# A hybrid decoder step on one core: a first norm that runs tile by tile on rows already landed, a swapped compression, a first turn of its own, a head norm summed by heads

### What does this kernel compute?

```python
def compress_blocks(rows, w1, pe, w2):
    ...
    pre = jnp.einsum('pd,pde->e', pe, w1)
    for i in range(r):
        pre = pre + jnp.einsum('bcpgd,pde->bcge', ch[:, i:i + nc], w1[i * CMP_STRIDE:(i + 1) * CMP_STRIDE])
    return jnp.einsum('bcge,ef->bcgf', jax.nn.silu(pre), w2)
...
    mod = jax.nn.silu(c) @ lp['w_ada'] + lp['b_ada']
    h = rmsnorm(x, lp['norm1']) * (1.0 + sc1) + sh1
    proj = h @ lp['w_in']
...
    gates = jax.nn.sigmoid(proj[..., GATE_OFF:IN_WIDTH].astype(jnp.float32)).reshape(B, T, 3, G, HPG, 1)
...
    mu = jnp.mean(y, axis=-1, keepdims=True)
    var = jnp.mean(jnp.square(y - mu), axis=-1, keepdims=True)
    y = ((y - mu) * lax.rsqrt(var + GN_EPS)).reshape(B, T, RWKV_WIDTH) * lp['ln_x_w'] + lp['ln_x_b']
    return (y + bonus) * g, S_T
```

### Which lines change?

The 4 MB of page buffers of the opening become one tile, `k.big`, that lives through the attention: it holds in turn the opening's pages, the rows of x, the `w_in` buffers, the states, the prompt's compression weights and four of the attention's key-value units.

1. Opening: the SP queue loads the first sample's pages first; the key `w1` is issued by ScalarE after its silu, the value `w1` by SP. The first turn has an order of its own, with the bias in its middle. The bias takes the position rows as the stationary operand, one column each, in four column strips of the array, and `w1` as the moving one.
2. The rows of x are loaded as the last turn's page buffers come free.
3. The first norm squares and sums each tile behind its transpose, scales by rstd in groups of four tiles, and ScalarE applies gain and shift of the prompt's columns.
4. The branch gates' matmuls have their weights (32 columns) stationary in four strips, and are then turned by tokens.
5. The head norm subtracts the mean within its matmul, sums the squares to 16 rows of heads, takes root and inverse on those, and spreads them back by a matmul.
6. The prompt's compression has the chunks stationary (33 columns, two strips) and `w1` moving; its weights are loaded during the head norm, and the phase's copies of rows move from VectorE to ScalarE.

```diff
-        raw = [sb(f"cmp_raw{i}", [P, PG, ROW]) for i in range(N_PAGES // PG)]
+        raw = [k.big[:, i, :, :] for i in range(N_PAGES // PG)]
...
+                for r in range(N_PAGES // PG):
+                    pages(0, r, True)
+                ada(0, 0, True)
+                sp.dma_start(w1[:, 1, :, :], A["cmp_v_w1"][0].rearrange("s d e -> d s e")).then_inc(s_wv, 16)
+                ada(0, 1, True)
+                ada(0, 2, True)
+                for r in range(N_PAGES // PG):
+                    pages(1, r)
+                for i in range(3, 6):
+                    ada(0, i)
+                for i in range(3):
+                    ada(1, i)
...
+                for r, (tile, x) in enumerate(zip(k.x_in, (A["x_prompt"][0, 0:P, :], A["x_prompt"][0, P:TP, :],
+                                                           A["x_sample"].rearrange("b t d -> (b t) d"), A["state_shift"][0]))):
+                    sp.wait_ge(s_t, (NB - 1) * N_PAGES + PG * (r + 1))
+                    sp.dma_start(tile, x).then_inc(k.s_x[r], 16)
@@ -228,16 +256,15 @@
-                for i, (a, b2, pe_) in enumerate(((A["cmp_k_w1"], A["cmp_k_w2"], A["cmp_k_pe"]),
-                                                  (A["cmp_v_w1"], A["cmp_v_w2"], A["cmp_v_pe"]))):
-                    act.dma_start(pe_rows[:, i, :], pe_[0]).then_inc(s_wl, 16)
-                    act.dma_start(w1[:, i, :, :], a[0].rearrange("s d e -> d s e")).then_inc(s_wl, 16)
-                    act.dma_start(w2[:, i, :], b2[0]).then_inc(s_wl, 16)
                 act.wait_ge(s_c, 32)
                 act.activation(c_act[:, :], c_rows[:, :], ACT.Silu).then_inc(s_silu, 1)
-                act.wait_ge(s_pe1, 2)
+                act.dma_start(w1[:, 0, :, :], A["cmp_k_w1"][0].rearrange("s d e -> d s e")).then_inc(s_wk, 16)
+                for i, (b2, pe_) in enumerate(((A["cmp_k_w2"], A["cmp_k_pe"]), (A["cmp_v_w2"], A["cmp_v_pe"]))):
+                    act.dma_start(pe_rows[:, i, :], pe_[0]).then_inc(s_wl, 16)
+                    act.dma_start(w2[:, i, :], b2[0]).then_inc(s_wl, 16)
                 with act.Fori(0, NB) as b:
                     copies(act, act.copy, 0, b, 0, N_PAGES)
+                    act.wait_ge(s_pe1, 3)
                     for i in range(2):
                         act.wait_ge(s_pre, 2 * b + 1 + i)
@@ -274,18 +302,28 @@
-                pe.wait_ge(s_wl, 16 * 6)
-                for i in range(2):
-                    ins = pe.transpose(k.bank[6][:, i * CB:(i + 1) * CB], pe_rows[:, i, :], k.ident[0:CB, 0:CB])
-                ins.then_inc(s_pe0, 1)
-                pe.wait_ge(s_pe1, 1)
-                for i in range(2):
-                    for s in range(CB):
-                        ins = pe.matmul(k.bank[7][:, i:i + 1], w1[:, i, s, :], peT[:, i, s:s + 1], start=(s == 0),
-                                        stop=(s == CB - 1))
-                ins.then_inc(s_pe0, 1)
                 pe.wait_ge(s_ready, 3)
-                pe.wait_ge(s_pe1, 2)
+                def pe_bias():
+                    pe.wait_ge(s_wl, 16 * 4)
+                    pe.wait_ge(s_wk, 16)
+                    pe.wait_ge(s_wv, 16)
+                    for i in range(2):
+                        ins = pe.transpose(k.bank[6][:, i * CB:(i + 1) * CB], pe_rows[:, i, :], k.ident[0:CB, 0:CB])
+                    ins.then_inc(s_pe0, 1)
+                    pe.wait_ge(s_pe1, 1)
+                    for i in range(2):
+                        for s in range(CB):
+                            j = s % 4
+                            ins = pe.matmul(k.bank[7][32 * j:32 * j + 1, i * P:(i + 1) * P], peT[:, i, s:s + 1], w1[:, i, s, :],
+                                            start=(s < 4), stop=(s >= CB - 4))
+                    ins.then_inc(s_pe0, 1)
+                    pe.wait_ge(s_pe1, 2)
+                    for i in range(2):
+                        ins = pe.matmul(k.bank[6][:, i:i + 1], bias_part[:, i * P:(i + 1) * P], k.ones[:, 0:1], start=True, stop=True)
+                    ins.then_inc(s_pe0, 1)
@@ -316,7 +354,28 @@
+                def first_turn():
+                    pages(0, 0, N_PAGES)
+                    for i in range(2):
+                        pe.wait_ge(s_pc[i], N_PAGES // 2)
+                    pe.wait_ge(s_wk, 16)
+                    compress_hidden(k, pe, NCS, w1, past, s_pre, (0,))
+                    chunk(0, 0)
+                    turned(0, 0)
+                    pe_bias()
+                    chunk(0, 1)
+                    turned(0, 1)
+                    compress_hidden(k, pe, NCS, w1, past, s_pre, (1,))
+                    pages(1, 0, 3)
+                    chunk(0, 2)
+                    turned(0, 2)
+                    pe.wait_ge(s_pe1, 3)
+                    pe.wait_ge(s_sil, 2)
+                    compress_out(k, pe, NCS, w2, sil, s_out)
@@ -372,7 +424,31 @@
+                dve.tensor_copy(peT[:, :, :], k.bank[6][:, 0:2 * CB].rearrange("p (i s) -> p i s", i=2)).then_inc(s_pe1, 1)
+                dve.wait_ge(s_part, 1)
+                dve.wait_ge(s_pe0, 2)
+                for j in range(4):
+                    ins = dve.tensor_copy(bias_part[32 * j:32 * j + 1, :], k.bank[7][32 * j:32 * j + 1, 0:2 * P])
+                ins.then_inc(s_pe1, 1)
+                dve.wait_ge(s_pe0, 3)
+                dve.tensor_copy(k.peb[:, :], k.bank[6][:, 0:2]).then_inc(s_pe1, 1)
+                rows(0, 1)
+                done(0, 1)
+                rows(0, 2)
+                done(0, 2)
+                compressed(0)
+                with dve.Fori(1, NB) as b:
                     copies(dve, dve.tensor_copy, 1, b, 0, 2)
                     rows(b, 0)
                     copies(dve, dve.tensor_copy, 1, b, 2, 8)
@@ -410,24 +482,21 @@
...
             def _(sp):
-                sp.dma_start(rows[0], A["x_prompt"][0, 0:128, :]).then_inc(s_x[0], 16)
-                sp.dma_start(rows[1], A["x_prompt"][0, 128:256, :]).then_inc(s_x[1], 16)
-                sp.dma_start(rows[2], A["x_sample"].rearrange("b t d -> (b t) d")).then_inc(s_x[2], 16)
-                sp.dma_start(rows[3], A["state_shift"][0]).then_inc(s_x[3], 16)
+                sp.wait_ge(s_t, KT)
                 for r in range(2):
-                    sp.dma_start(k.w_in[r][:, :, :], A["w_in"][0].rearrange("(k p) n -> p k n", p=P)
+                    sp.dma_start(k.w_in[r], A["w_in"][0].rearrange("(k p) n -> p k n", p=P)
                                  [:, :, w_in_column(r):w_in_column(r) + 2 * P]).then_inc(k.s_w_in[r], 16)
...
             def _(pe):
+                def summed(t):
+                    pe.wait_ge(s_q, t + 1)
+                    return pe.matmul(k.bank[4][:, 0:NT], k.ones[:, :], tmp[:, t, :], start=(t == 0), stop=(t == KT - 1))
                 for i in range(4):
-                    pe.wait_ge(s_x[i], 16)
+                    pe.wait_ge(k.s_x[i], 16)
                 for t in range(KT):
                     if t >= 4:
+                        pe.wait_ge(s_c, t - 3)
                     for i, (at, n) in enumerate(ROWS + ((NT, NB),)):
-                        ins = pe.transpose(k.bank[t % 4][:, at:at + n], rows[i][0:n, t * P:(t + 1) * P],
-                                           k.ident[0:n, 0:n])
+                        ins = pe.transpose(k.bank[t % 4][:, at:at + n], k.x_in[i][:, t * P:(t + 1) * P], k.ident[0:n, 0:n])
                     ins.then_inc(s_t, 1)
+                    if t >= 3:
+                        summed(t - 3)
+                for t in range(KT - 3, KT):
+                    ins = summed(t)
+                ins.then_inc(s_s, 1)
             @block.scalar
             def _(act):
                 for t in range(KT):
                     act.wait_ge(s_t, t + 1)
-                    act.copy(k.xT[:, t, :], k.bank[t % 4][:, 0:NT]).then_inc(s_c, 1)
+                    act.copy(k.xT[:, t, :], k.bank[t % 4][:, 0:NT])
                     act.copy(k.hT[:, t, NT:NX], k.bank[t % 4][:, NT:NX]).then_inc(s_c, 1)
-    norm_block(k, "b1", k.xT, k.hT, C_NORM1, 0, 16, k.rkvT[:, 0:KT, 0:NT])
-def norm_block(k, pfx, src, dst, gain_col, shift, scale, tmp=None):
...
+                for t in range(KT):
+                    act.wait_ge(s_n, t // Q + 1)
+                    act.activation(k.hT[:, t, 0:TP], tmp[:, t, 0:TP], ACT.Identity, bias=k.mod[:, t, 0:1], scale=g[:, t, 0:1])
+            @block.vector
+            def _(dve):
+                step = Chain(dve, s_v)
+                gain = k.par[:, C_NORM1:C_NORM1 + KT].unsqueeze(2).to_broadcast([P, KT, NC])
+                dve.scalar_tensor_tensor(out=g[:, :, :], in0=k.mod[:, KT:2 * KT, :], scalar=1.0, in1=gain,
+                                         op0=ALU.add, op1=ALU.mult).then_inc(s_g, 1)
+                for t in range(KT):
+                    dve.wait_ge(s_c, t + 1)
+                    dve.tensor_tensor(tmp[:, t, :], k.xT[:, t, :], k.xT[:, t, :], ALU.mult).then_inc(s_q, 1)
+                dve.wait_ge(s_sd, 1)
+                step(dve.reciprocal(rstd[:, :], sd[:, :]))
```

(208 more changed lines are left out.)

199 lines of the change are left out of this document (104 added, 95 removed).

### Where does the old version spend its time?

How to read it: one execution, slowest core, us unless ns; L and a number is a source line. 1 busy time by engine, 2 the same in 40 slices (tenths; PEclk the granted TensorE clock), 3 DMA queues, 4 the chain that set the end, 5 groups by cost and what they waited for, 6 DMA issues and landing times. The chain is left out here.

```text
span 2758.9 us, 49010 instructions
## 1 busy us (share of the span) xinstructions
PE 2374.0 (86%) x21123; PEld 1733.4 (63%) x21123; DVE 751.4 (27%) x2030; ACT 315.6 (11%) x716; POOL 70.1 (3%) x119
## 2 busy tenths in 40 slices
PE   5999999499999967774876897799999999999996
PEld 4677677377777857753754576556665665666563
DVE  0211111320123044436465213411122121112215
ACT  0100110101210000010332101110001011000011
POOL 0000000000000000000112001000000000000000
PEclk9999999699999977676698898899999999999998
DMA  5888885343334430012747612899999999999991
GB/s 219 316 324 314 304 337 200 127 111 100 114 122 136 105 131 5 5 32 69 172 155 291 239 61 104 334 425 425 426 416 426 421 424 426 417 421 426 421 422 44
DMA packets 205116, 687.57 MB, mean 249 GB/s; under 512 B 38986, under 2 KB 85019, under 8 KB 165371
## 3 DMA queue, kind: packets, MB, share of 16 engines
q1 hardware_dynamic: 194706, 640.42, 59.6%
q0 software_dynamic: 7056, 38.29, 4.2%
q10 hardware_dynamic: 3220, 6.86, 0.6%
HBM read 687.09 MB, written 19.86 MB: 256 GB/s over the span
## 5 line engine op out<-in xcount | busy, mean ns | idle before, releaser
L2540 PE MATMUL bank<-sb_gate_w,sb_x_picked 128*64 128x256 f32 x2048 | 331.0, 388 | 52.5 <-DMA sb_up_w<-in_w_up_dram 52.5
L588 PE MATMUL bank<-sb_hT,sb_w_in 128*128 128x296 f32 (+1 forms) x1408 | 356.5, 413 | 14.7 <-PEq L471 14.7
L588 PEld LDWEIGHTS bank<-sb_hT,sb_w_in 128*128 128x128 f32 x1408 | 269.0, 192 | 97.3 <-issue 19.2
L2540 PE MATMUL bank<-sb_up_w,sb_x_picked 128*64 128x256 f32 x2048 | 330.0, 387 | 0.0
L2540 PEld LDWEIGHTS bank<-sb_gate_w,sb_x_picked 128*64 128x64 f32 x2048 | 175.6, 140 | 124.2 <-issue 79.8
L2565 PE MATMUL bank<-sb_down_w,sb_hiddenT 128*64 128x512 f32 x1024 | 226.8, 594 | 9.0 <-ACT sb_x_picked L2622 9.0
L397 PE MATMUL bank<-sb_cmp_xT,sb_cmp_w 128*128 128x254 f32 x1024 | 223.4, 379 | 6.7 <-ACT sb_cmp_xT L213 5.8
L397 PEld LDWEIGHTS bank<-sb_cmp_xT,sb_cmp_w 128*128 128x128 f32 x1024 | 193.2, 190 | 39.0 <-ACT sb_cmp_xT L213 8.4
L2540 PEld LDWEIGHTS bank<-sb_up_w,sb_x_picked 128*64 128x64 f32 x2048 | 179.4, 140 | 48.5
L2692 DVE TENSOR_TENSOR sb_hidden<-sb_hidden,bank 128x256 f32<-128x256 f32 x32 | 13.5, 421 | 679.9 <-ACT sb_hidden L2630 679.9
L2565 PEld LDWEIGHTS bank<-sb_down_w,sb_hiddenT 128*64 128x64 f32 x1024 | 84.2, 137 | 128.9 <-issue 115.3
(11 more groups left out here) (549 smaller groups left out, 2482.9 us busy)
## 6 DMA issues: line engine op xcount, KB each, us to landing
sb_gate_w<-in_w_gate_dram SPq DMA_DIRECT2D x64, 2048.0 KB, 16.6
sb_up_w<-in_w_up_dram SPq DMA_DIRECT2D x64, 2048.0 KB, 21.2
sb_down_w<-in_w_down_dram SPq DMA_DIRECT2D x64, 2048.0 KB, 16.6
sb_w_ada<-in_w_ada_dram SPq DMA_DIRECT2D x48, 2048.0 KB, 10.9
sb_w_in<-in_w_in_dram SPq DMA_DIRECT2D x22, 2048.0 KB, 8.2
sb_cmp_raw<-in_cache_cmp_kv_dram SPq DMA_DIRECT2D x128, 256.0 KB, 7.7
sb_sample_kv<-in_w_out_dram SPq DMA_DIRECT2D x16, 1024.0 KB, 10.8
sb_sample_kv<-in_state_win_kv_dram SPq DMA_DIRECT2D x8, 1024.0 KB, 15.1
```

Source lines behind the costliest of these rows:

```text
L588: ins = pe.matmul(bank[j % 4][:, 0:wide], ch[:, t, j % 2 * P:(j % 2 + 1) * P], hT[:, t, 0:wide], start=(t == 0), stop=(t == KT - 1))
L2540: ins = pe.matmul(bank[b][64 * half:64 * half + 64, col:col + 256], x[:, t, b * 64:b * 64 + 64], w[i][:, t % CK, half * 256:half * 256 + 256],
```

### How fast was the old version?

| what | us |
|---|---|
| median of 3 runs (2758.69 to 2765.48) | 2762.85 |
| the profiled execution: its own time, its span | 2760.75, 2758.9 |
| TensorE, VectorE, ScalarE busy | 2374.0, 751.4, 315.6 |
| TensorE's first page transposes | 64.75 |
| first matmul of the second turn | 121.82 |
| VectorE's last copy of the opening begins | 492.14 |
| transposes of the x rows on TensorE from | 510.55 |
| the norm's last VectorE instruction begins | 550.47 |
| head norm on TensorE and VectorE from | 1241.37 |
| row phase on TensorE from | 1277.23 |
| last copy of the compressed prompt values begins | 1325.69 |

### What happened to the run time?

The edit saved 3.3% of the run time.

The changed kernel takes 2674.21 us (median of 4 runs, 2661.96 to 2675.26) against 2764.16 us of the kernel before on the same chip (4 runs, 2758.69 to 2766.17). The ratio is 0.9667, 95% interval 0.9636 to 0.9699: faster, by 90 us between the medians. The profiled execution has a span of 2673.5 us against 2758.9 us, so the trace has 85.4 us to account for.

A forecast was written before the change was run, and what follows sets the result against it. Five stages were taken to end on chains of their own, with TensorE the limit in the opening's turns and input projection. Cuts of 27, 18, 8, 15 and 25 us sum to 93: 2762.85 - 93, about 2670 us, range 2645 to 2700.

The forecast's parts named there:

- the squares and sums of the first norm: First norm: squares and sums run behind the transposes, to save about 4 us.
- Row phase, forecast 25 us: Row phase: weight wait moved and passes shortened, some given back as transposes and tables end last; 25 us gained.
- the weight wait goes behind the head norm: Row phase: the wait of 12.26 us for the weights is hidden behind the head norm.
- the weight-bound passes shrink to 12 us: Row phase: 27.51 us of weight-bound passes become perhaps 12 us.
- Opening, forecast 27 us: Opening: page work from about 20 us, a bias of some 7 us; 27 us gained of the 57.
- a few microseconds lost to weights that land late: Opening: the loss to late weights allowed for within the 27 us gain; given only as a few microseconds.
- First norm, forecast 18 us: First norm: earlier rows of x, squares and sums behind transposes, and ScalarE's overlap together gain 18 us.
- The landing of x during the opening: Before the first norm's first transpose: the rows' part of an 18.91 us gap goes, about 10 us.
- The overlap of ScalarE with the scaling: First norm: ScalarE's work overlaps the 4.96 us scaling, to save another 4 us.
- Gates, forecast 8 us: Gates: 96 narrow passes of 11.04 us become 32 wide ones in four strips, about 2.5 us; 8 us gained.
- Head norm, forecast 15 us: Head norm: inverse on fewer columns (14.55 us; 1.95 us for 288), one pass fewer, one product spread out; 15 us.
- The rival of the forecast: Crowded first-turn loads, late input weights and shared-tile loads delay projection and attention, say 2780 us; chance of slower 0.02.

### Why was the prediction right, and where its terms were off?

The time was forecast at 2670 us, and 2674.21 us was measured. The reason given holds in the main: five stages each ended on a chain of their own, the change shortened the chains, and each stage gave its gain to the end. One step of it failed, the squares and sums of the first norm. The main cause of the 90 us is the sum of the cuts that the stages show: row phase 30.25 us, opening 22.70 us, head norm 14.13 us, first norm 13.63 us, gates 8.45 us. What follows them was 1432.5 us and is 1430.5 us, and 1425.5 to 1440.4 us in five more kernels with the same code, so no loss or gain shows there. Three cuts were undone one at a time (the swapped compression, its early loads, the bias in strips). Nobody took back the first norm, the gates or the head norm alone; for these the cause is read off the rows of their stages.

The total came out closer than its parts. The five stages were forecast at 93 us and gave 89.2 us, with the opening 4.3 us and the first norm 4.4 us too low and the row phase 5.3 us above; that these nearly cancel is luck.

**Row phase, forecast 25 us, measured 30.25 us.** The step (the weight wait goes behind the head norm, the weight-bound passes shrink to 12 us) was right and its terms were mis-sized. The forecast took off the wait of 12.26 us; what went is all 18.8 us that passed before the first product, the wait and 6.50 us of transposes that ran ahead of it. The passes shrank by 17.5 us (27.51 to 10.05 us) and not by 15.5. Set against that, some 3 us were to come back as transposes and tables end last; it was 6.1 us, as 9.0 us pass from the last of these products to the next phase, and 2.9 us before. Of the 9.0 us the transposes take 4.3 us, and VectorE's tables hold the last copy for 1.7 us after TensorE is done (1240.5 to 1242.20 us). With the swap alone undone the passes took 27.49 us and the phase was 17.1 us longer; with the loads alone put back into the phase it was 17.4 us longer. So both are worth about what they save. The Trainium skill, "TensorEngine Tiling (Array Packing)", section Performance Considerations, names this move for at most 64 moving columns: stationary and streaming operands swapped, and then strips of columns. The trace agrees: 128 passes with 30 moving columns took 215 ns each, and 128 with 33 stationary columns in two strips 79 ns.

**Opening, forecast 27 us, measured 22.70 us.** The forecast had page work from 20 us and a bias of 7 us. Against the 64.75 us before, these two alone make 37.8 us, so "a few microseconds lost to weights that land late" had to cover the 11 us between that and 27. Pages started at 15.34 us, 49.4 us earlier, and the bias with its strips took 6.7 us inside the turn. Of these 42.7 us, 20 were lost again. In the first turn 14.1 us went: 6.46 us of waiting for `w_ada`, 2.0 us for pages, and 3.6 us because the 32 passes around the wait took 7.24 us where 32 take 3.64 us, at a granted clock of 0.69 from 55 to 66 us; the remaining 2.0 us are small waits. In the seven turns behind it 5.9 us went, 4.3 us of it waits for `w_ada` that had been 0.4 us. The mis-sized term is that loss: it was to be 11 us and was 20. The largest wait stood behind pages that were not needed until 84.94 us. With that load moved ahead of half of those pages alone, the waits fell from 10.8 to 4.8 us and the opening to 463.5 us. These 5.9 us are more than the 4.3 us by which the stage fell short, and they are the order of the loads and not the amount. With the bias alone put back into its old form, its work was 20.3 us longer and the opening 11.8 to 14.2 us: the strips are the larger part of the stage's gain, and the rest is the earlier silu and page work. The Trainium skill, "DMA: Bandwidth & Descriptors", section Issuing engines are not separate DMA queues, says that transfers issued from any engine's queue end up on the same 16 DMA engines. The trace agrees: from 22 to 36 us their share was 1.05 before, with both `w1` on ScalarE's queue, and 1.03 with one of them on the other queue.

**First norm, forecast 18 us, measured 13.63 us in the profiled execution.** It was a sum of three. The landing of x during the opening was put at 10 us and gave 10.9 us (18.41 us from the opening's last copy to the first transpose, 7.48 us after). The overlap of ScalarE with the scaling was put at 4 us and gave 2.4 us (14.09 us from the reciprocal to the next stage, 11.71 us after). Squares and sums behind the transposes were put at 4 us and gave 0.3 us (27.05 and 26.73 us). This is the step that failed. Running these steps behind each other can hide only time in which TensorE is idle, and TensorE was busy 25.1 of the 27.05 us before, and is busy 26.2 of 26.73 us after, at a mean granted clock of 0.62 and 0.64: at equal clock there were 2 us to hide. What does move this part is the clock. It stood at 0.50 from 476 to 496 us, and there a tile with its sum took 1.99 us against 1.12 us at full clock. In six kernels with this same norm, 2 to 9 of 12 such steps ran at the lower clock, and the norm took 40.7 to 46.9 us accordingly. So against the one trace of the kernel before, the stage's gain is 12.7 to 18.9 us by execution, and 18 us is near its upper end. With 6.5 us of extra matmuls ahead of the norm, the clock stayed at 1.00 up to it and fell all the same once it ran.

**Gates, forecast 8 us, measured 8.45 us**, with the code of the projection before them unchanged: 96 passes of 11.04 us became 32 of 2.15 us and 6 of 0.81 us that wait 0.79 us, which is 7.3 us. In five more kernels with this code the stage gained 7.7 to 8.3 us.

**Head norm, forecast 15 us, measured 14.13 us.** The inverse went from 14.55 to 1.94 us as forecast, 12.6 us. One pass fewer and one product more make only 1.5 us together, where 2.4 us were forecast.

**Not in the forecast: the scan**, which the change leaves alone, took 265.05 us and not 259.28 us in the profiled execution. Five more kernels with the same scan took 259.6 to 262.3 us. It is scatter of single executions, and it hid 3 to 5 us of the gain in this trace, which shows 85.4 us where the medians show 90 us.

The rival of the forecast (crowded loads and a shared tile that hold projection and attention back, 2780 us) showed up only as 10.8 us of waits for `w_ada` in the opening. In the projection TensorE's idle time before its matmuls fell from 14.7 to 12.3 us with the loads in the shared tile.

### What carries over to other kernels?

Count a many-part change by the stages between barriers: each part is then priced by the chain that ends its own stage. Before two steps are overlapped, look how busy their common engine is: fusing saved 0.3 us where TensorE was busy 25 of 27 us. A matmul loop with few moving columns is paid by its weight loads (27.5 us for 128 passes with 1 column and with 30), so make the small side stationary and put it in column strips; and load for the next stage beneath one that moves no data. When work is pulled to the front of a pipeline, order its loads by when each is needed, as the first turns run with the transfers full; and do not price work that TensorE does just after a pause at its full clock. Before a single trace is read to the microsecond, see how far the same stage scatters in other traces.

### What did the runs show of the hardware?

- TensorE ran at half clock (1.2 of 2.4 GHz) for nearly 20 us, the last 14 of them unbroken work. In the changed kernel its rows are busy 8.00 of 8.00 us (482 to 490) and 6.00 of 6.00 us (490 to 496) with a granted clock of 0.50. When the clock came back differed by 7 tile steps between executions of the same norm code.
- Two 2 MB loads of `w1` (rows of 512 bytes), issued by ScalarE, each kept the next issue on that queue for 10.07 and 10.35 us, and with them everything else on ScalarE. In the changed kernel the one such load left there keeps the next issue 7.22 us, and the silu, which is in front, no longer pays for it.
- The 4 MB of the same weights came at 291 GB/s with nothing else in flight and the DMA engines at a share of 1.03 (1219 to 1233 us, with the loads put back into the row phase), and the opening's mix at 383 to 394 GB/s at a share of 1.03 to 1.04 (near 1, all 16 engines are busy). The share alone does not tell the rate.
- 128 passes bound by their weight loads take the same time at either clock. Windows of the kernel before, the bias and the prompt's compression (TensorE busy, weight loads busy, granted clock third from the end):

```profile
36.75:64.20 27.45, 27.45 (x128) 27.38 (x128) 0.00 (x0) 0.00 (x0) 0.00 (x0) 1.00 0.24 91
1296.00:1323.50 27.50, 27.50 (x128) 27.37 (x128) 0.00 (x0) 0.29 (x1) 0.00 (x0) 0.50 0.00 1
```

- Profiled executions of a scan with the same instructions differed by 5.5 us (265.05 and 259.59 us). The longest has an idle time of 4.78 us for which the profile shows no releaser, but one of 4.56 us at the same place stands in a trace whose scan took 259.90 us, so that is not the difference; what made it stays open.
